# S5 parameter arithmetic moved from GpSimd to VectorE, its sign copies to ScalarE

## The chip, the cores and the metric

The kernel runs on the 8 cores of one Trainium2 chip. A core has a matrix engine (PE, TensorE), three engines for elementwise work (DVE is VectorE, ACT is ScalarE, POOL is GpSimd), a queue engine (SP, SyncE) that issues transfers, and 16 DMA engines. Each engine runs its own list of instructions in order; they meet only at semaphores. The metric is the device time in microseconds of the slowest core.

## The reference

One layer of an encoder runs on a prompt of 1024 tokens and a sample of 512. Only its S5 branch matters here:

```
h = x + W_o( sig(g_s5) * S5branch(xn) + sig(g_conv) * ConvBranch(xn) )     xn = RMSNorm(x)
h = h + CrossAttn(RMSNorm(h), RMSNorm(mem));  h = h + SwiGLU(RMSNorm(h));  final RMSNorm
S5, for each of 2 directions x 32 groups, with 64 complex states and 16 channels:
    dt    = exp(log_dt)          A_bar = exp(A * dt)          (complex)
    B_bar = ((A_bar - 1) / A) * B
    h_t   = A_bar * h_(t-1) + B_bar u_t ;   y_t = Re(C h_t)
```

A_bar, its powers up to 8 and B_bar depend on weights alone. They are small arrays: 128 partitions (64 states, real and imaginary halves) x 64 columns (2 directions x 32 groups), and 8 or 16 times that for the powers and for B_bar.

## The kernel before

Each core takes 208 tokens of its own and computes the S5 states of the rest of its sequence, up to 816 columns, too. The work is one list of 150 weight slots, each 128 x 1024 of weights in float32 (`STAGES`, line 60): keys (slots 0 to 7), values (8 to 15), u (16 to 19, the S5 input projection), conv (20 to 31), gate (32 to 47), co, glu, wo, q, xo, gate-up and down. For most slots a weight is split in two: ACT copies a rounded high part (`hi`, WHI<-WR), DVE subtracts for the low part (`lo`, WLO<-WR,WHI), and PE multiplies with both. DVE's `lo(n + 2)` stands in tick n of its own loop over the slots (line 1514 on), so PE can't begin slot n + 2 before DVE has come through tick n. The same loop of DVE carries in its ticks: `key_out` (2 to 8), `x_tile` (2, 4, 5, 7, 8, 10, 11, 13, X_TICKS), which makes RL and sums squares in XACC, `x_norm` (16), `u_out` (17 to 20), two `v_table` in each of 17, 18 and 19, `chunk_powers` (20), then eight S5 ticks (21 to 28, S5_TICKS) and the scan. The names below are of this loop: a tick is one pass of it.

S5 runs in four parts. The parameters (line 529 on) are POOL's before the change: `exp_range`, `step`, `angles`, `magnitude`, `factors`, `powers`, `b_bar` and `signed_powers`, a chain in which nearly each instruction waits for the one before it. ScalarE makes the sines in between (tick 3). From B_bar (tiles BBX, BBY) and the signed powers (PVR, PVI) come 16 V tables (tile VN): POOL makes ten, DVE six (ticks 17 to 19). POOL then makes W tables (WQ), the first two of which need nothing else. `u_out` writes the projected input to UB, SP stores it and loads it back reordered as U (`u_store`, `u_load`), and from U and V tables PE makes chunk states (`s5_states`, S5 ticks); DVE and POOL fold them with `fold_straight` (TERMS, on DVE), `fold_turned` (TERMS, on POOL) and `fold_sum`. `chunk_powers` makes the powers ER, EI that both folds need.

PE's results go round four banks: result r waits until r - 4 has been taken (`free`). Results of the u stage are three to a slot (own tokens, two halves of the rest) and are taken by `u_out`. So PE can begin the long products of slot u2 only when `u_out(1)` has taken its first, and u1 has the same tie to `u_out(0)`. In DVE's order `u_out(1)` stands behind the first two V tables.

Of the kernel before, what the change touches and what calls it, by code (L numbers as in the profile page):

```python
# [131 lines left out]
def build(nc, io, scratch):  # L132
# [222 lines left out]
    def _(pool):  # L355
# [10 lines left out]
        def together(*made_now):  # L366

            for ins in made_now:
                ins.then_inc(S("pool_step"), 1)
            made[0] += len(made_now)  # L370
            pool.wait_ge(S("pool_step"), made[0])

        def mul(out, a, b):
            return nc.gpsimd.tensor_tensor(out, a, b, ALU.mult)

        def ts(out, a, s1, s2, op0, op1=None):
            then(nc.gpsimd.tensor_scalar(out, a, s1, s2, op0, op1) if op1 is not None
                 else nc.gpsimd.tensor_scalar(out, a, s1, None, op0))  # L378

        def add_scaled(out, a, s, cut):  # L380
            ts(cut, a, s, None, ALU.mult)
            tt(out, out, cut, ALU.add)

        A_RE, A_IM, DT, AR, AI, CR, CI, CIS, E, X9, X10, X11, X12, X13, X14, X15 = (PA[:, j, :] for j in range(16))

        def exp_range(x):

            ts(X12, x, 0.5, -87.0, ALU.mult, ALU.max)
            ts(X12, X12, 88.0, None, ALU.min)
            ts(X13, X12, LOG2E, ROUND + 127.0, ALU.mult, ALU.add)  # L390
            ts(X14, X13, -(ROUND + 127.0), None, ALU.add)
            add_scaled(X12, X14, -LN2_HI, X15)
            add_scaled(X12, X14, -LN2_LO, X15)
            ts(X13.bitcast(I32), X13, -ROUND, 2.0 ** 23, ALU.add, ALU.mult)

        def exp_series(out):

            terms = 9
            ts(X15, X12, 1.0 / math.factorial(terms), None, ALU.mult)
            for n in range(terms - 1, 0, -1):  # L400
                ts(X15, X15, 1.0 / math.factorial(n), None, ALU.add)
                tt(X15, X15, X12, ALU.mult)
            ts(X15, X15, 1.0, None, ALU.add)
            tt(X15, X15, X13, ALU.mult)
            tt(out, X15, X15, ALU.mult)

        def step():

            exp_series(DT)
            together(mul(AR, A_RE, DT), mul(AI, A_IM, DT))  # L410

        def angles():

            ts(X11, AI, 1.0 / (2 * math.pi), ROUND, ALU.mult, ALU.add)
            ts(X11, X11, -ROUND, None, ALU.add)
            for turn in TWO_PI:
                add_scaled(AI, X11, -turn, X12)
            ts(AI, AI, 3.1415925, -3.1415925, ALU.min, ALU.max)
            nc.gpsimd.tensor_scalar(X9, AI, 1.0, None, ALU.mult).then_inc(S("angles"), 1)
            nc.gpsimd.tensor_scalar(X10, AI, 0.5, None, ALU.mult).then_inc(S("angles"), 1)  # L420

        def magnitude():
            exp_range(AR)
            exp_series(E)

        def factors():

            pool.wait_ge(S("consts_in"), 7 * 16)
            pool.wait_ge(S("sines"), 2)
            together(mul(X10, X10, X10), mul(AI, E, X9))  # L430
            ts(X10, X10, -2.0, 1.0, ALU.mult, ALU.add)
            together(mul(AR, E, X10), mul(X14, AI, A_IM), mul(X13, AI, A_RE))
            ts(X11, AR, -1.0, None, ALU.add)
            together(mul(X9, X11, A_RE), mul(X15, X11, A_IM))
            together(nc.gpsimd.tensor_tensor(X9, X9, X14, ALU.add), nc.gpsimd.tensor_tensor(X13, X13, X15, ALU.subtract))
            pool.wait_ge(S("inverse"), 1)
            together(mul(CR, X9, INV[:]), mul(CI, X13, INV[:]), nc.gpsimd.tensor_scalar(PR[:, 1], AR, 1.0, None, ALU.mult),
                     nc.gpsimd.tensor_scalar(PI[:, 1], AI, 1.0, None, ALU.mult), nc.gpsimd.memset(PR[:, 0], 1.0),
                     nc.gpsimd.memset(PI[:, 0], 0.0))
            ts(CIS, CI, plus, None, ALU.mult)  # L440

        plus, minus = sgn[:, 0:1], sgn[:, 1:2]

        def raise_powers(re, im, k, n, cut):

            a, b = (e[:, 1:n + 1] for e in (re, im))
            c, d = (e[:, k:k + 1].to_broadcast([P, n, GD]) for e in (re, im))
            t1, t2, t3, t4 = (t[:, 0:n] for t in cut)
            together(mul(t1, a, c), mul(t2, b, d), mul(t3, a, d), mul(t4, b, c))
            together(nc.gpsimd.tensor_tensor(re[:, k + 1:k + n + 1], t1, t2, ALU.subtract),  # L450
                     nc.gpsimd.tensor_tensor(im[:, k + 1:k + n + 1], t3, t4, ALU.add))

        def powers():
            for k in (1, 2, 4):
                raise_powers(PR, PI, k, k, [CUTA[:, j] for j in range(4)])

        def signed_powers():

            for out, src, n, sign, down in ((PVR, PR, C, 1.0, 0), (PVI, PI, C, plus, 0),
                                            (PWR, PR, NPOW, 1.0, 1), (PWI, PI, NPOW, -1.0, 1)):  # L460
                for d in range(2):
                    a = src[:, 0:n, d * GROUPS:(d + 1) * GROUPS]
                    nc.gpsimd.tensor_scalar(out[:, 0:n, d * GROUPS:(d + 1) * GROUPS], a[:, ::-1] if d == down else a,
                                            sign, None, ALU.mult).then_inc(S("powers_made"), 1)
            nc.gpsimd.tensor_scalar(LR[:], PR[:, C], 1.0, None, ALU.mult).then_inc(S("powers_made"), 1)
            nc.gpsimd.tensor_scalar(LI[:], PI[:, C], minus, None, ALU.mult).then_inc(S("powers_made"), 1)

        def b_bar(d):
            cr, ci = (a[:, d * GROUPS:(d + 1) * GROUPS].unsqueeze(2).to_broadcast([P, GROUPS, GP]) for a in (CR, CIS))
            if d == 0:  # L470
                pool.wait_ge(S("bc_in"), 64)
            together(mul(CUTB[0][:], BY[:, d], ci), mul(BBX[:, d], BX[:, d], cr),
                     mul(CUTB[1][:], BX[:, d], ci), mul(BBY[:, d], BY[:, d], cr))
            nc.gpsimd.tensor_tensor(BBX[:, d], BBX[:, d], CUTB[0][:], ALU.add).then_inc(S("bb_made"), 1)
            nc.gpsimd.tensor_tensor(BBY[:, d], BBY[:, d], CUTB[1][:], ALU.subtract).then_inc(S("bb_made"), 1)
            pool.wait_ge(S("bb_made"), 2 * (d + 1))
# [1236 lines left out]
```

## Time and profile before

| | us |
|---|---|
| median of 3 runs | 637.46 (636.68 to 637.96) |
| span of the profiled execution, slowest core (core 7) | 630.2 |
| spans of the 8 cores | 622.2 to 630.2 |
| around the span (median less span) | 7.3 |
| PE busy | 538.5 (85%) |
| DVE busy | 451.7 (72%) |
| POOL busy | 304.0 (48%) |
| ACT busy | 266.7 (42%) |

The page gives the profiled execution by its span, 630.2 us from the first instruction to the last; what lies around the span is taken as the 7.3 us to the median. The page shares the chain that ended last as PE 50%, DVE 23%, POOL 15%. All of POOL's share lies in the first 106 us: these are the parameters. Times in rows are microseconds from the start of the span, durations of single groups of instructions in nanoseconds where the row says mean ns.

### The profile page before, as it was taken

What the parts mean: (1) busy time and instruction counts of PE and PEld (TensorE: products, weight loads), DVE (VectorE), ACT (ScalarE), POOL (GpSimd) and SP (SyncE); (2) the same over time, 40 slices, a digit from 0 to 9 for tenths busy, and PEclk for the clock granted to TensorE, in tenths of its full rate; (3) what the DMA queues carried; (4) which work ended last, traced back from release to release, by engine and by line L of the source; (5) the groups of instructions that cost most, each with busy time, mean ns of one, the idle gap of its engine ahead of it and who ended that gap; (6) DMA issues with size and microseconds to landing.
All of it is one profiled execution on the core that took longest, in us unless ns stands there. A gap on an engine that the chain in (4) does not pass through costs nothing.

```text
span 630.2 us, 9455 instructions; the slowest of 8 cores (622.2 to 630.2 us)
## 1 busy us (share of the span) xinstructions
PE 538.5 (85%) x3524; PEld 517.7 (82%) x3524; DVE 451.7 (72%) x732; ACT 266.7 (42%) x461; POOL 304.0 (48%) x308
## 2 busy tenths in 40 slices
...
GB/s 226 337 242 310 66 94 32 60 125 188 215 35 84 33 68 153 183 214 68 93 76 101 211 177 152 218 134 101 117 213 212 236 224 216 222 222 216 231 134 54
DMA packets 33469, 99.15 MB, mean 157 GB/s; under 512 B 4688, under 2 KB 11088, under 8 KB 33424
## 3 DMA queue, kind: packets, MB, share of 16 engines
...
## 4 chain that ended last, share of the span: by engine, by line
PE 50%; DVE 23%; POOL 15%; issue 4%; DMA 3%; ACT 3%; SPq 0%; DVEq 0%; POOLq 0%; ACTq 0%
PE bank L613 17%; PE bank L616 8%; PE bank L649 6%; POOL PA L378 4%; PE bank L603 3%; PE bank L604 3%; PE bank L605 3%; POOL PA L364 3%; DMA WR<-W_all 3%; DVE CUTE L1233 2%; PE bank L750 2%; DVE UB L1319 2%; DVE CUTV L1233 2%; PE bank L771 1%; DVE S L1391 1%
## 5 line engine op out<-in xcount | busy, mean ns | idle before, releaser
L1223 DVE TENSOR_TENSOR WLO<-WR,WHI 128x1024 fp32r<-128x1024 f32 x118 | 147.6, 1256 | 16.5 <-ACT WHI L973 16.3
L973 ACT ACTIVATE WHI<-WR 128x1024 fp32r<-128x1024 f32 x118 | 123.3, 1051 | 46.3 <-DMA WR<-W_all 25.7
L649 PE MATMUL bank<-XF,WR 128*128 128x208 f32 (+1 forms) x512 | 99.8, 351 | 11.2 <-DVE TG L1429 5.3
L649 PEld LDWEIGHTS bank<-XF,WR 128*128 128x128 f32 x512 | 93.2, 196 | 14.8 <-issue 13.9
L613 PE MATMUL bank<-HNP,WHI 128*128 128x416 f32 x352 | 104.3, 366 | 0.0
L616 PE MATMUL bank<-HNP,WLO 128*128 128x208 f32 x352 | 84.1, 259 | 0.0
L574 POOL TENSOR_TENSOR SUMS<-SUMS,SQS 128x208 f32<-128x208 f32 x20 | 28.6, 1428 | 100.8 <-ACT SQS L1032 100.8
L616 PEld LDWEIGHTS bank<-HNP,WLO 128*128 128x128 f32 x352 | 67.0, 190 | 0.0
L613 PEld LDWEIGHTS bank<-HNP,WHI 128*128 128x128 f32 x352 | 63.1, 188 | 0.4
L364 POOL TENSOR_TENSOR AC<-UP,RB 128x208 f32<-128x208 f32 x22 | 33.0, 1501 | 55.9 <-DVE UP L1493 55.9
L973 ACT ACTIVATE VT<-bank 128x512 f32<-128x512 f32 x16 | 9.6, 598 | 117.1 <-PE bank L731 117.1
L613 PE MATMUL bank<-ACTP,WHI 128*128 128x416 f32 x176 | 52.6, 367 | 0.0
L616 PE MATMUL bank<-ACTP,WLO 128*128 128x208 f32 x176 | 43.8, 256 | 0.0
L561 POOL TENSOR_TENSOR CO<-CO,G 128x208 f32<-128x208 f32 x8 | 6.8, 870 | 72.5 <-DVE CO L1540 72.5
L603 PE MATMUL bank<-RH,WLO 128*128 128x408 f32 x64 | 23.6, 369 | 20.6 <-DVE UB L1319 20.6
L1127 ACT ACTIVATE G<-TG,bgate 128x208 f32<-128x208 f32 x16 | 7.5, 468 | 70.3 <-DVE TG L1429 70.2
L750 PE MATMUL bank<-U,VT 128*128 128x128 f32 x128 | 22.7, 333 | 13.6 <-DVE TERMS L1375 13.6
L514 POOL TENSOR_TENSOR TERMS<-SWAP,EI 128x408 f32<-128x408 f32 x16 | 22.0, 1389 | 25.1 <-ACT SWAP L973 12.4
L616 PEld LDWEIGHTS bank<-ACTP,WLO 128*128 128x128 f32 x176 | 33.6, 191 | 0.0
L973 ACT ACTIVATE PART<-bank 128x208 f32<-128x208 f32 x52 | 17.8, 341 | 37.2 <-PE bank L613 37.1
L603 PE MATMUL bank<-MN,WLO 128*128 128x256 f32 x64 | 20.6, 322 | 14.6 <-DVE MN L1220 9.9
L613 PEld LDWEIGHTS bank<-ACTP,WHI 128*128 128x128 f32 x176 | 32.5, 188 | 0.1
...
## 6 DMA issues: line engine op xcount, KB each, us to landing
WR<-W_all SPq DMA_DIRECT2D x150, 512.0 KB, 4.5
...
U<-scratch_U SPq DMA_DIRECT2D x4, 920.0 KB, 9.4
...
```

The source lines that it names most:

```text
L364: then(nc.gpsimd.tensor_tensor(out, a, b, op))
L378: else nc.gpsimd.tensor_scalar(out, a, s1, None, op0))
L514: nc.gpsimd.tensor_tensor(TERMS[i % 2][:, :, :, 1, :], SWAP[i % 2][:], fold_powers(EI, i), ALU.mult).then_inc(S("turned_terms"), 1)
L574: nc.gpsimd.tensor_tensor(SUMS[:], SUMS[:], SQS[k % 2][:], ALU.add).then_inc(S("summed"), 1)
L603: mm(out, w[1], x[0], start=first, stop=False)
L613: return mm(out[:, 0:2 * OWN], w[0], x.rearrange("p h t -> p (h t)"), start=first, stop=last)
L616: return mm(out[:, 0:OWN], w[1], x[:, 0], start=False, stop=False)
L649: last = mm(bank(r)[:, 0:width], WR[n % RAWS][:, c * P:(c + 1) * P], x(k), start=k == 0, stop=k == len(cols) - 1)
L750: last = mm(PS[6 + i % 2][:, j * ROWS:(j + 1) * ROWS], VT[i % 2][:, j * P:(j + 1) * P], U[:, QUAD * q + j, d * RC:d * RC + ROWS], start=Tr ...
L973: return nc.scalar.activation(out, in_, ACT.Copy, scale=scale)
L1223: return V.tensor_tensor(out, full, part.bitcast(F32), ALU.subtract)
L1233: return V.tensor_tensor(out, a, b, ALU.mult)
```

## The change

The parameter functions go from POOL's program to DVE's and are spread over DVE's ticks 0, 1, 3, 5, 6, 7 and 9 (PARAM_TICKS), each behind `lo(n + 2)` and ahead of `x_tile`. A product and a sum that POOL made with two instructions become one (`scalar_tensor_tensor`). ScalarE makes the signed copies of the powers: those for the V tables in its tick 7, those for the W tables in tick 10, and it makes the sines in tick 2 instead of 3. POOL's first work is now the V tables, which wait for `bb_made` and `input_powers`. Nothing else moves.

```diff
+PARAM_TICKS = (0, 1, 3, 5, 6, 7, 9)
@@ POOL
-        pool.wait_ge(S("params_in"), 48)
-        exp_range(DT)
-        step()
-        angles()
-        magnitude()
-        factors()
-        powers()
-        for d in range(2):
-            b_bar(d)
-        signed_powers()
-        pool.wait_ge(S("powers_made"), 10)
+        pool.wait_ge(S("bb_made"), 4)
+        pool.wait_ge(S("input_powers"), 4)
         pool.wait_ge(S("mem_lo"), KT)
...
         pool.wait_ge(S("c_signed"), 1)
+        pool.wait_ge(S("output_powers"), 4)
         w_table(W_POOL[0])
@@ ACT
+        def input_powers():
+            act.wait_ge(S("powers_raised"), 2)
+            for out, src, scale, down in ((PVR, PR, 1.0, 0), (PVI, PI, sgn[:, 0:1], 0)):
...
+            copy(LR[:], PR[:, C]).then_inc(S("chunk_steps"), 1)
+            copy(LI[:], PI[:, C], sgn[:, 1:2]).then_inc(S("chunk_steps"), 1)
+        def output_powers():
+            act.wait_ge(S("bb_made"), 4)
...
-            if n == 3:
+            if n == PARAM_TICKS[1] + 1:
                 act.wait_ge(S("angles"), 2)
...
+            if n == PARAM_TICKS[4] + 1:
+                input_powers()
+            if n == PARAM_TICKS[6] + 1:
+                output_powers()
@@ DVE
+        def exp_range(x):
+            ts(X12, x, 0.5, -87.0, ALU.mult, ALU.max)
+            ts(X12, X12, 88.0, None, ALU.min)
+            ts(X13, X12, LOG2E, ROUND + 127.0, ALU.mult, ALU.add)
+            ts(X14, X13, -(ROUND + 127.0), None, ALU.add)
+            for part in (LN2_HI, LN2_LO):
+                then(stt(X12, X14, -part, X12, ALU.mult, ALU.add))
+            ts(X13.bitcast(I32), X13, -ROUND, 2.0 ** 23, ALU.add, ALU.mult)
+        def exp_series(out):
+            terms = 9
+            ts(X15, X12, 1.0 / math.factorial(terms), None, ALU.mult)
+            for n in range(terms - 1, 0, -1):
+                then(stt(X15, X15, 1.0 / math.factorial(n), X12, ALU.add, ALU.mult))
+            then(stt(X15, X15, 1.0, X13, ALU.add, ALU.mult))
+            tt(out, X15, X15, ALU.mult)
...
+            for tick, made in zip(PARAM_TICKS, (step_sizes, angles, magnitudes, factors, powers)):
+                if n == tick:
+                    made()
+            for d in range(2):
+                if n == PARAM_TICKS[5 + d]:
+                    b_bar(d)
             if n in X_TICKS:
                 x_tile(X_TICKS.index(n))
```

On DVE, in ticks 0 to 2, two weight splits and the norm of the keys stood in a row before (WLO is the low part of a weight, NTM and RM belong to the norm):

```order
L1223 TENSOR_TENSOR WLO_59<-WR_51,WHI_55 128x1024
L1223 TENSOR_TENSOR WLO_57<-WR_52,WHI_53 128x1024
L1213 TENSOR_TENSOR NTM<-RM 128x256
L1220 SCALAR_TENSOR_TENSOR NTM<-bank,NTM 128x256
L1216 TENSOR_SCALAR NTM<-NTM 128x256
L1247 TENSOR_TENSOR RM<-RM,NTM 128x256
L1313 TENSOR_TENSOR KEYS<-bank,RM 128x256 x2
```

Now the first exponential and the two products behind it (`step_sizes`, tick 0) stand between the two splits (PA holds the parameters):

```order
L1128 TENSOR_TENSOR WLO_59<-WR_51,WHI_55 128x1024
L1121 TENSOR_SCALAR PA<-PA 128x64
L1122 TENSOR_SCALAR PA<-PA 128x64
L1121 TENSOR_SCALAR PA<-PA 128x64
L1122 TENSOR_SCALAR PA<-PA 128x64
L1125 SCALAR_TENSOR_TENSOR PA<-PA 128x64 x2
L1121 TENSOR_SCALAR PA<-PA 128x64
L1122 TENSOR_SCALAR PA<-PA 128x64
L1125 SCALAR_TENSOR_TENSOR PA<-PA 128x64 x9
L1118 TENSOR_TENSOR PA<-PA 128x64
L1138 TENSOR_TENSOR PA<-PA 128x64 x2
L1128 TENSOR_TENSOR WLO_57<-WR_52,WHI_53 128x1024
```

Twenty instructions of 64 columns now stand between the two splits, and eight (the angles) between the second split and the norm; tick 3 has the second exponential, tick 5 the factors, tick 6 the powers, and ticks 7 and 9 one direction of B_bar each.

On POOL, the end of the parameters and the first V table before (PVR to LI are the signed copies, VN the V tables):

```order
L474 TENSOR_TENSOR BBX<-BBX,CUTB_88 128x512
L475 TENSOR_TENSOR BBY<-BBY,CUTB_89 128x512
L463 TENSOR_SCALAR PVR<-PR 128x8x32 x2
L463 TENSOR_SCALAR PVI<-PI,sgn 128x8x32 x2
L463 TENSOR_SCALAR PWR<-PR 128x9x32 x2
L463 TENSOR_SCALAR PWI<-PI 128x9x32 x2
L465 TENSOR_SCALAR LR<-PR 128x64
L466 TENSOR_SCALAR LI<-PI,sgn 128x64
L364 TENSOR_TENSOR VN<-BBX,PVR 128x512
L364 TENSOR_TENSOR CUTP<-BBY,PVI 128x4x128
L491 TENSOR_TENSOR VN<-VN,CUTP 128x512
```

POOL's list now, from its first instruction on:

```order
L1694 MEMSET const-float32-0.0 128x1
L1694 MEMSET const-float32-1.0 128x1
L1694 MEMSET const-bfloat16-1.0 128x1
L1694 MEMSET const-uint8-127 128x1
L355 UNCONDITIONAL_BRANCH
L365 ISA
L365 TENSOR_TENSOR VN<-BBX,PVR 128x512
L365 TENSOR_TENSOR CUTP<-BBY,PVI 128x4x128
L380 TENSOR_TENSOR VN<-VN,CUTP 128x512
```

POOL has nothing ahead of the V tables any more; its order from there on is as it was.

On ACT the six copies for the V tables and the scan (PVR, PVI, LR, LI) stand behind the x tile of its tick 7 and ahead of the high part that DVE needs in tick 8; the four for the W tables (PWR, PWI) stand behind the x tile of tick 10.

## Rows read from the trace of the kernel before

**Rows 1.** Waits, first 300 us: engine line waited for: us in total, times, longest

```profile
DVE VN L1233 <- POOL LI L466: 18.3, 1, 18.3
...
PE bank L603 <- DVE UB L1319: 20.6, 1, 20.6
```

**Rows 2.** DVE timeline: start us, us, engine line op out<-in [idle before <-releaser]

```profile
18.89 2.48 DVE L1223 TENSOR_TENSOR WLO<-WR,WHI 128x1024 fp32r<-128x1024 f32 x2
...
33.82 1.27 DVE L1223 TENSOR_TENSOR WLO<-WR,WHI 128x1024 fp32r<-128x1024 f32 x1 [4.57 <-ACT WHI L973]
...
52.51 1.26 DVE L1223 TENSOR_TENSOR WLO<-WR,WHI 128x1024 fp32r<-128x1024 f32 x1 [0.77 <-ACT WHI L973]
...
71.39 0.38 DVE L1213 TENSOR_TENSOR NTX<-RB 128x210 f32<-128x210 f32 x1 [3.02 <-ACT RB L992]
...
81.48 1.64 DVE L1223 TENSOR_TENSOR WLO<-WR,WHI 128x1024 fp32r<-128x1024 f32 x1
83.04 0.52 DVE L1319 TENSOR_TENSOR UB<-bank,RB 128x208 f32<-128x208 f32 x1
...
86.42 1.55 DVE L1223 TENSOR_TENSOR WLO<-WR,WHI 128x1024 fp32r<-128x1024 f32 x1
106.25 1.63 DVE L1233 TENSOR_TENSOR VN<-BBX,PVR 128x512 f32<-128x512 f32 x1 [18.28 <-POOL LI L466]
...
115.66 0.51 DVE L1319 TENSOR_TENSOR UB<-bank,RB 128x208 f32<-128x208 f32 x1
...
142.85 0.11 DVE L1353 MEMSET ER<- 128x64 f32 x1
...
165.25 0.36 DVE L1337 TENSOR_TENSOR XC<-bank,RB 128x210 f32<-128x210 f32 x1
```

**Rows 3.** DVE timeline where POOL has no arithmetic running

```profile
158.74 0.69 DVE L1233 TENSOR_TENSOR CUTE<-ER 128x512 f32<-128x512 f32 x1
...
162.60 0.22 DVE L1233 TENSOR_TENSOR CUTE<-ER 128x64 f32<-128x64 f32 x1
...
241.24 0.23 DVE L1213 TENSOR_TENSOR TURN<-TURN,S 128x64 f32<-128x64 f32 x1
241.50 0.23 DVE L1394 TENSOR_TENSOR TURN<-TURN,S 128x64 f32<-128x64 f32 x1
```

**Rows 4.** Weight splits of DVE at 430 to 500 us: duration ns min/median/max

```profile
L1223 DVE TENSOR_TENSOR WLO<-WR,WHI x25: 1205/1216/1661, 430.9 to 498.7; 128x1024 fp32r<-128x1024 f32 x25
```

**Rows 5.** POOL timeline, columns as in rows 2

```profile
85.83 1.07 POOL L374 TENSOR_TENSOR CUTB<-BX,PA 128x512 f32<-128x512 f32 x1
86.85 2.05 POOL L374 TENSOR_TENSOR BBY<-BY,PA 128x512 f32<-128x512 f32 x1
...
106.23 1.10 POOL L364 TENSOR_TENSOR VN<-BBX,PVR 128x512 f32<-128x512 f32 x1
...
141.98 1.10 POOL L364 TENSOR_TENSOR VN<-BBX,PVR 128x512 f32<-128x512 f32 x1
...
145.69 1.10 POOL L364 TENSOR_TENSOR VN<-BBX,PVR 128x512 f32<-128x512 f32 x1
```

**Rows 6.** PE timeline, columns as in rows 2

```profile
67.21 3.06 PE L649 MATMUL bank<-XF,WR 128*128 128x208 f32 x16
...
116.21 0.71 PE L603 MATMUL bank<-RH,WLO 128*128 128x408 f32 x1 [20.56 <-DVE UB L1319]
...
126.68 2.98 PE L649 MATMUL bank<-XF,WR 128*128 128x208 f32 x16
129.35 0.50 PE L603 MATMUL bank<-RH,WLO 128*128 128x408 f32 x1
...
138.46 5.86 PE L649 MATMUL bank<-XF,WR 128*128 128x210 f32 x32
```

**Rows 7.** Window 35 to 41: busy of PE PEld DVE ACT POOL, PEclk, DMA share, GB/s

```profile
35.00:41.00 6.00, 5.86 (x28) 5.86 (x29) 5.97 (x7) 5.30 (x8) 5.50 (x7) 0.52 0.67 162
```

**Rows 8.** DMA issues: out<-in engine op xcount, KB each, median us to landing

```profile
U<-scratch_U SPq DMA_DIRECT2D x4, 920.0 KB, 9.4
```

More of the change, by code:

```diff
@@ L364, in tt @@
             then(nc.gpsimd.tensor_tensor(out, a, b, op))
[L366 to L460, printed above, removed]
-                for d in range(2):
[L462 to L476, printed above, removed]
@@ L1249, in _, with raise_powers @@
         plus, minus = sgn[:, 0:1], sgn[:, 1:2]
-        def raise_powers(re, im, k, n, cut):
+        def raise_powers(re, im, k, n, cut, done=None):
             a, b = (e[:, 1:n + 1] for e in (re, im))
@@ L1256, in raise_powers @@
             together(mul(t1, a, c), mul(t2, b, d), mul(t3, a, d), mul(t4, b, c))
-            together(V.tensor_tensor(re[:, k + 1:k + n + 1], t1, t2, ALU.subtract),
-                     V.tensor_tensor(im[:, k + 1:k + n + 1], t3, t4, ALU.add))
+            raised = (V.tensor_tensor(re[:, k + 1:k + n + 1], t1, t2, ALU.subtract),
+                      V.tensor_tensor(im[:, k + 1:k + n + 1], t3, t4, ALU.add))
+            if done is None:
+                together(*raised)
+                return
@@ new lines, in raise_powers @@
+            for ins in raised:
+                ins.then_inc(S(done), 1)
+        A_RE, A_IM, DT, AR, AI, CR, CI, CIS, E, X9, X10, X11, X12, X13, X14, X15 = (PA[:, j, :] for j in range(16))
+        def exp_range(x):
[6 more added lines that the diff above has]
+            ts(X13.bitcast(I32), X13, -ROUND, 2.0 ** 23, ALU.add, ALU.mult)
@@ new lines, in angles, with magnitudes @@
+        def angles():
+            ts(X11, AI, 1.0 / (2 * math.pi), ROUND, ALU.mult, ALU.add)
+            ts(X11, X11, -ROUND, None, ALU.add)
+            for turn in TWO_PI:
+                then(stt(AI, X11, -turn, AI, ALU.mult, ALU.add))
+            ts(AI, AI, 3.1415925, -3.1415925, ALU.min, ALU.max)
+            V.tensor_scalar(X9, AI, 1.0, None, ALU.mult).then_inc(S("angles"), 1)
+            V.tensor_scalar(X10, AI, 0.5, None, ALU.mult).then_inc(S("angles"), 1)
+        def magnitudes():
+            exp_range(AR)
+            exp_series(E)
@@ new lines, in factors @@
+        def factors():
+            dve.wait_ge(S("consts_in"), 7 * 16)
+            dve.wait_ge(S("sines"), 2)
+            together(mul(X10, X10, X10), mul(AI, E, X9))
+            ts(X10, X10, -2.0, 1.0, ALU.mult, ALU.add)
+            together(mul(AR, E, X10), mul(X14, AI, A_IM), mul(X13, AI, A_RE))
+            ts(X11, AR, -1.0, None, ALU.add)
+            together(mul(X9, X11, A_RE), mul(X15, X11, A_IM))
+            together(V.tensor_tensor(X9, X9, X14, ALU.add), V.tensor_tensor(X13, X13, X15, ALU.subtract))
+            dve.wait_ge(S("inverse"), 1)
+            together(mul(CR, X9, INV[:]), mul(CI, X13, INV[:]), V.tensor_scalar(PR[:, 1], AR, 1.0, None, ALU.mult),
+                     V.tensor_scalar(PI[:, 1], AI, 1.0, None, ALU.mult), V.memset(PR[:, 0], 1.0), V.memset(PI[:, 0], 0.0))
+            ts(CIS, CI, plus, None, ALU.mult)
```

34 lines of the change are left out of this document (32 added, 2 removed).

## The prediction

> **What bounds the kernel now.** I read the waits first, then the timelines of DVE, POOL and PE for the first 170 us, where all that the change touches lies. Two waits stand out [rows 1]: DVE waits 18.3 us for LI, POOL's last parameter copy, and PE waits 20.6 us for a UB that stands behind the V tables on DVE. The chain is: POOL's parameters to 106.25, then DVE without a gap to 165.25, where the first S5 tick begins with XC [rows 2]. So two lists decide when S5 starts: POOL's until 106.25 and DVE's behind it. What follows (eight S5 ticks and the scan) has the same instructions in both kernels. The difference in total time is therefore how far XC at 165.25 moves, and I carry the sum to there. But DVE isn't idle ahead of its wait. Between 18.89 and 88.0 it makes the weight splits that PE needs, and the change puts the new work exactly there.
>
> **DVE, ticks 0 to 9: what is added.** A dependent 64-column instruction of DVE takes 0.26 (241.24 to 241.50), six of 512 columns 3.86 (158.74 to 162.60) [rows 3]. By the code 50 steps of the parameters wait for the one before: 50 x 0.26 = 13.0. Another 14 stand in groups that wait once; no row has them alone, they lie between 0 and 0.26, and I take 0.15: 2.1. The powers are groups of six at 64, 128 and 256 columns, on a line from 1.1 (64) to 3.86 (512): 1.1 + 1.5 + 2.3 = 4.9. B_bar is twelve of 512: 7.7. Sum 27.7. The steps on immediates and the fused ones aren't in a row by themselves at 64 columns; at 0.20 or 0.30 instead of 0.26 the sum is 25 or 30.
>
> **What it takes away there.** From 18.89 to tick 10 at 52.51 DVE took 33.6. Of this 6.0 was idle: 4.57 and 0.77 [rows 2], 0.67 by a smaller wait. The 4.57 was ScalarE waiting for POOL's angles ahead of a weight's high part, and goes: DVE has the angles by about 28. POOL's small instructions also cost DVE some: two splits take 1.27 and 1.26 [rows 2] where the later ones take 1.21 [rows 4], and up to 1.6 there; I take 1.6 in all for the stretch. Its own work is thus 26.0, and tick 10 comes at 18.9 + 26.0 + 27.7 = 72.6, not 52.5. No wait for PE, a weight or x is added: their loads are asked for by instructions that come later too.
>
> **The new contention.** From 72.6 POOL runs V tables beside ticks 10 to 16. The two timelines show what that means [rows 2, 5]. The split at 86.42 takes 1.55, since it gets through only when POOL's CUTB (from 85.83, 1.07) is done, and POOL's next, BBY at 86.85, takes 2.05 instead of 1.07 since it waits for the split. In the V tables of both engines the two go strictly by turns: DVE's six instructions take 9.41 from 106.25 to 115.66 [rows 2], against 3.86 alone, 0.93 more for each. UB, which reads a bank, isn't held: 0.51 at 115.66 with POOL busy and 0.52 at 83.04.
>
> The Trainium skill ("SBUF — State Buffer", section "Who interferes with whom") has it that a DVE instruction with two SBUF inputs and a GpSimd one that reads SBUF take one port in turn, and the later blocks for all of the other's time. By that rule the price would be POOL's full 1.1 us an instruction, not 0.93: 13 in place of 11 below. The 9.41 here is nearer 0.93.
>
> Ticks 10 to 15 hold twelve such instructions (six splits, three RL, three XACC), 13.1 of work. A large one has not been seen beside a V table, only beside smaller POOL work: 0.34 more (86.42, against 1.21) is the low end, 1.1 the high end. I take 0.93, since back-to-back instructions meet POOL every time: 11.2. Tick 15 ends at 72.6 + 13.1 + 11.2 = 96.9.
>
> **PE in between.** PE needs slot 15, then whole(u0), the sums and ScalarE's roots. Before, x_norm began 4.2 after PE's u0 (67.21 to 71.39) [rows 2, 6]. Split 15 is done at 88.8, split 14 at 86.8. PE, short of splits, runs its first microseconds after a gap at the lower clock: 0.52 in 35 to 41, which is 1.2 GHz, after 3.2 us of idling [rows 7]. I take 4.5 for slot 14 and 2.9 for slot 15: u0 at 94.2, x_norm at 98.4 (71.39 before).
>
> **x_norm to the V tables.** Up to u_out(0) DVE took 11.65 (71.39 to 83.04); of this 3.1 were turns of POOL's powers (the split at 81.48 took 1.64, against 1.21), so 8.5 is its own. Nine small instructions, two of 816 columns and a split now meet V tables; those that follow one which reads a bank lose half a turn. I count 9.7, so u_out(0) is at 116.6. With u_out(0), split 19 and its turn, 5.0, the first V table is at 121.6 (106.25 before).
>
> POOL by then: 12 instructions in ticks 10 to 15, 2 in the gap, 15 to here, of 36 that it has (ten V, two W tables). So the first pair of DVE's tables still meets it: 9.4, the measured time. u_out(1) comes at 131.0, not 115.66. POOL is through soon after, where it had V tables until 149.
>
> **The end.** In 115.66 to 165.25 lie 49.6 us of DVE, much of it turns with POOL. Alone the next table pairs take 3.9 each, and chunk_powers 11.5 by the line above (groups of six at 64, 128, 256, 512 and 64 columns, 9.9, and the smaller ones around them), where it took 22.4 (142.85 to 165.25). Now PE binds instead: u2's products wait for u_out(1)'s first result. At full clock they take 9.1 and u3 11.8 (126.68 to 138.46, of which 9.1 is from 129.35) [rows 6], in sum 20.9; before, with a slow start after the idling, 22.2 (116.21 to 138.46). So: 131.4 + 20.9 = 152.3, last UBs 1.5, chunk_powers 11.5: **165.3, against 165.25**. The 18.3 us wait, and 15 us of turns with POOL, are paid with 27.7 us of DVE's list and 20 us of new turns.
>
> Close behind is the U path: u_store and u_load (9.4) [rows 8] and PE's first two states would be done near 164.5, one microsecond ahead of their reader. It hides nothing, but a large gain of DVE's alone would end on it; PE's conv products moved by 14 us stand ahead of the states. ScalarE's ten copies lie in its slack, since it waits for DVE all through this stretch; if they came late, DVE's split in tick 8 would wait for them, a microsecond or two.
>
> The sum for the profiled execution is 630.2 + 0.0, and with the 7.3 around the span the median of the runs: 637.5.
>
> **Rivals.**
> (1) *Faster: the turns are cheap.* If a large instruction loses 0.34 as at 86.42, ticks 10 to 15 save 7, and of x_norm's 9.7 half goes, 5. The list ends at 90, PE's u0 and x_norm about 5 sooner, u_out(0) 10 sooner; then PE's u1 (10.5 after its gap), u2, u3 bind, and XC comes 8 to 10 us sooner: 628 to 629. With half of that, 633. For it: the row at 86.42. Against: DVE's next instruction was a wait there, and where it had more to do turns were strict.
> (2) *Slower: PE's clock.* If the gaps of PE in ticks 10 to 15 (a slot of 2.9 every 2 to 6 us) leave it at 1.2 GHz through slots 14 and 15 and u0, as in 35 to 41, these take 5.1, 5.1 and 5.8: x_norm at 104. POOL gets four instructions further meanwhile and the first pair pays 3 less: +3, 640.5. It decides as soon as PE is later than DVE's 96.9 by more than POOL's head start gives back. Dependent steps at 0.30 add 2 and more: 643.
> (3) *Neither side shows:* the start of S5 moves sooner, but u_load's landing and PE's states hold the first folds; the gain ends at 1 to 2 us, 636.
>
> **How the numbers follow.** My forecast is the balance, 637.5; a measurement of this kernel can tell about 0.2% (1.3 us) from no change. Balance within that bound, (3) in part: 0.23. Faster, by (1) wholly or in part, or by cheaper steps: 0.40. Slower, by (2), or by dearer steps or turns of 1.1: 0.37. The last terms are differences of large sums, each good to 2 or 3 us, so the middle case has no great share. Range 630 to 644: it leaves out the full form of (1) and the sum of all the dear ends.
>
> **What would show it.** Right: no DVE wait for POOL at 88; tick 10's split near 72; splits, RL and XACC of ticks 10 to 15 at about 2.0 each; XC near 165; chunk_powers near 11.5; PE waiting for WLO again and again in the first 90 us and for UB only briefly. Wrong at the turns: these instructions near 1.5. Wrong at the clock: PE at 0.5 through 85 to 100. Wrong altogether: ScalarE or DVE waiting long for `sines` or the signed powers, or DVE's 64-column steps far from 0.26.

## The result and the profile after

The changed kernel takes 641.3 us (median of 20 executions, the fastest 638.4). The kernel before took 637.6 us beside it (20 executions, the fastest 636.7). The ratio is 1.0047, interval 1.0031 to 1.0064. So the change costs 0.3 to 0.6 per cent. The range held the time. The forecast of no change (637.5, within 0.2 per cent) missed, and "faster", my largest chance at 0.40, missed by more; "slower" had 0.37.

Later runs met many executions in which some pairs of cores (0 and 1, 2 and 3, ...) had a lower clock, so beside the time I give the mean span, with its standard error, of the pairs whose mean granted clock was 0.92 or more (called undisturbed below), against the same of the kernel before in the same job.

First the timeline of DVE in the changed kernel, on its slowest core (core 3). The columns are those of [rows 2].

```profile
19.49 1.22 DVE L1128 TENSOR_TENSOR WLO<-WR,WHI 128x1024 fp32r<-128x1024 f32 x1
20.63 0.19 DVE L1121 TENSOR_SCALAR PA<-PA 128x64 f32<-128x64 f32 x1
...
22.52 2.30 DVE L1125 SCALAR_TENSOR_TENSOR PA<-PA 128x64 f32<-128x64 f32 x9
...
72.22 1.22 DVE L1128 TENSOR_TENSOR WLO<-WR,WHI 128x1024 fp32r<-128x1024 f32 x1
73.36 1.92 DVE L1125 SCALAR_TENSOR_TENSOR RL<-XS,gains,RH 128x816 fp32r<-128x816 f32 x1
75.20 2.13 DVE L1276 TENSOR_TENSOR XACC<-XACC,SQ 128x1026 f32<-128x1026 f32 x1
77.36 2.17 DVE L1128 TENSOR_TENSOR WLO<-WR,WHI 128x1024 fp32r<-128x1024 f32 x1
...
91.79 4.05 DVE L1128 TENSOR_TENSOR WLO<-WR,WHI 128x1024 fp32r<-128x1024 f32 x2
99.49 1.41 DVE L1118 TENSOR_TENSOR NTX<-RB 128x210 f32<-128x210 f32 x1 [3.66 <-ACT RB L873]
...
117.45 0.52 DVE L1302 TENSOR_TENSOR UB<-bank,RB 128x208 f32<-128x208 f32 x1
...
122.04 1.77 DVE L1138 TENSOR_TENSOR VN<-BBX,PVR 128x512 f32<-128x512 f32 x1
...
132.10 0.51 DVE L1302 TENSOR_TENSOR UB<-bank,RB 128x208 f32<-128x208 f32 x1
...
155.12 0.86 DVE L1302 TENSOR_TENSOR UB<-bank,RF 128x408 f32<-128x408 f32 x1 [2.82 <-PE bank L486]
...
156.64 0.11 DVE L1337 MEMSET ER<- 128x64 f32 x1
...
168.30 0.36 DVE L1320 TENSOR_TENSOR XC<-bank,RB 128x210 f32<-128x210 f32 x1
```

The wait of 18.3 us for LI of [rows 1] is gone. In its place stands the parameter work in ticks 0 to 9: tick 10's split is at 72.22, where it was at 52.51 [rows 2]. From there the same split that takes 1.22 alone takes 2.0 to 2.2, and RL takes 1.92 where it takes 1.06 alone. These are the turns with POOL, whose V tables now start at 72.39:

```profile
72.39 2.02 POOL L365 TENSOR_TENSOR VN<-BBX,PVR 128x512 f32<-128x512 f32 x1 [71.94 <-DVE BBY L1240]
...
167.92 2.93 POOL L403 TENSOR_TENSOR TERMS<-SWAP,EI 128x408 f32<-128x408 f32 x2 [34.45 <-DVE EI L1346]
```

POOL, which worked without a gap, now idles 72 us ahead of its tables and 34 us behind them. The work went from an engine that was full in this stretch to another that is full now: DVE's waits there, 18.3 and 6.0 us [rows 1, 2], are filled by the new steps and the new turns.

I follow four points on all cores, as means over the eight: XC (the begin of S5), TURN (the begin of the scan), TOTAL (the last norm) and the end.

| profile | XC | TURN | TURN to TOTAL | TOTAL to end | timed spans (undisturbed pairs), difference to before |
|---|---|---|---|---|---|
| before | 164.9 | 235.1 | 228.9 | 162.1 | |
| changed | 166.7 | 236.8 | 228.7 | 168.1 | |
| before, second profile | 165.3 | 235.3 | 231.8 | 162.1 | 626.3, +0.6 |
| changed, second | 165.1 | 237.6 | 229.8 | 162.2 | 629.0, +2.2 |
| changed, third | 166.8 | 239.2 | 229.5 | 162.2 | 629.1, +3.4 |

(The 231.8 has two cores at a clock of 0.81, shown with the last experiment.) The +0.6 of before against itself, with a standard error of 0.7, shows how far such differences can be trusted. At TURN the changed kernel is 1.7, 2.4 and 4.0 us late in three profiles, against 235.2 in both of before. That is the size of the measured 3.0 us (0.47 per cent of 637.6). The 6.0 us between TOTAL and the end in the first profile is another matter. Here are two stretches near the end, of the changed kernel's first profile and then of before (PEclk is the third column from the right):

```profile
460.00:500.00 40.00, 40.00 (x261) 39.83 (x260) 34.10 (x52) 28.11 (x51) 18.30 (x16) 0.94 0.66 219
...
580.00:620.00 40.00, 40.00 (x247) 39.93 (x247) 23.59 (x27) 20.54 (x29) 5.41 (x5) 0.89 0.56 185
```

```profile
460.00:500.00 40.00, 40.00 (x270) 39.76 (x269) 35.08 (x54) 28.49 (x52) 18.25 (x17) 1.00 0.72 220
...
580.00:620.00 40.00, 40.00 (x268) 39.77 (x266) 21.57 (x27) 18.69 (x28) 6.04 (x6) 1.00 0.51 170
```

PE is busy all the time in both, and the granted clock is lower in one. Whether the change has a part in that is one question for the experiments; the other is what lies between XC and TURN.

### The profile page after: what moved, and what is told of

Its sections match the earlier page's. It is cut to its first block, busy times and chain, and to the rows that moved or that the text cites. A ratio compares the mean times of both kernels' runs of the same rounds, so it can differ in the third digit from the quotient of the medians.

```text
span 638.0 us, 9435 instructions; the slowest of 8 cores (628.2 to 638.0 us)
## 1 busy us (share of the span) xinstructions
PE 556.0 (87%) x3524; PEld 531.3 (83%) x3524; DVE 471.5 (74%) x826; ACT 270.9 (42%) x471; POOL 221.2 (35%) x179
## 4 chain that ended last, share of the span: by engine, by line
PE 56%; DVE 31%; issue 5%; ACT 4%; DMA 3%; SPq 1%; DVEq 0%; ACTq 0%
PE bank L494 18%; PE bank L497 8%; PE bank L530 7%; PE bank L484 4%; PE bank L486 4%; PE bank L485 4%; DVE WLO L1128 4%; DMA WR<-W_all 3%; PE bank L631 2%; DVE XACC L1276 1%; PE bank L652 1%; DVE S L1375 1%; PE bank L622 1%; DVE S L1374 1%; PE bank L654 1%
## 5 line engine op out<-in xcount | busy, mean ns | idle before, releaser
L1128 DVE TENSOR_TENSOR WLO<-WR,WHI 128x1024 fp32r<-128x1024 f32 x118 | 151.8, 1290 | 11.9 <-ACT WHI L854 11.6
L530 PE MATMUL bank<-XF,WR 128*128 128x208 f32 (+1 forms) x512 | 104.0, 361 | 13.7 <-DVE TT L1330 3.9
L530 PEld LDWEIGHTS bank<-XF,WR 128*128 128x128 f32 x512 | 97.0, 203 | 17.7 <-issue 14.4
L494 PE MATMUL bank<-HNP,WHI 128*128 128x416 f32 x352 | 106.2, 371 | 0.0
L494 PE MATMUL bank<-ACTP,WHI 128*128 128x416 f32 x176 | 56.6, 387 | 0.0
L497 PE MATMUL bank<-ACTP,WLO 128*128 128x208 f32 x176 | 45.8, 268 | 0.0
L365 POOL TENSOR_TENSOR VN<-BBX,PVR 128x512 f32<-128x512 f32 x10 | 15.7, 1568 | 72.6 <-DVE BBY L1240 71.9
L497 PEld LDWEIGHTS bank<-ACTP,WLO 128*128 128x128 f32 x176 | 36.3, 206 | 0.0
L494 PEld LDWEIGHTS bank<-ACTP,WHI 128*128 128x128 f32 x176 | 35.1, 203 | 0.1
L1575 DVE COPY YC<-bank 26x512 f32<-26x512 f32 x8 | 5.4, 679 | 36.6 <-PE bank L654 36.6
## 6 DMA issues: line engine op xcount, KB each, us to landing
XR<-xT SPq DMA_DIRECT2D x1, 832.0 KB, 14.1
```

The costliest lines, as they stand in the source:

```text
L365: then(nc.gpsimd.tensor_tensor(out, a, b, op))
L494: return mm(out[:, 0:2 * OWN], w[0], x.rearrange("p h t -> p (h t)"), start=first, stop=last)
L497: return mm(out[:, 0:OWN], w[1], x[:, 0], start=False, stop=False)
L530: last = mm(bank(r)[:, 0:width], WR[n % RAWS][:, c * P:(c + 1) * P], x(k), start=k == 0, stop=k == len(cols) - 1)
L1128: return V.tensor_tensor(out, full, part.bitcast(F32), ALU.subtract)
```

## The experiments

**The changed kernel again**, unchanged.

> The changed kernel again, beside the others of this series. On record it was 641.3 against 637.6. Its first S5 tick (XC) came only 1.8 us later on the mean of the 8 cores (166.7 against 164.9), but the stretch from there to the end, which has the same instructions, took 466.9 against 461.3. In that stretch a granted clock of 0.81 appears behind 460 us, which the kernel before does not have. Theory A (the clock is a property of this kernel): 0.81 again behind 460, the rest from XC about 467, 641. Theory B (it was the chip or the hour): no 0.81, rest 461 to 462, total 638 to 639.

Measured: ratio 1.012 (0.9991 to 1.0249), too wide to say more; spans 629.0 +- 0.8 against 626.8 +- 0.2 of before. Clock 0.932 to 0.944, and no stretch at 0.81 in the last 180 us on any core, so the change doesn't always bring the 6.0 us. But XC to TURN takes 72.5 us, where before takes 70.2 and the first profile of the changed kernel 70.1. DVE and SP of core 0 show why:

```profile
152.30 4.85 SPq L309 DMA_DIRECT2D scratch_U<-UB  x8
157.25 10.49 SPq L317 DMA_DIRECT2D U<-scratch_U  x3
...
163.87 0.36 DVE L1320 TENSOR_TENSOR XC<-bank,RB 128x210 f32<-128x210 f32 x1
167.48 1.81 DVE L1359 TENSOR_TENSOR TERMS<-bank,ER 128x408 f32<-128x408 f32 x2 [3.25 <-issue]
```

XC is at 163.87, earlier than I said. But the first fold, TERMS, is 3.6 us behind it and not 0.3. By the program it waits for `u_stored1`, which the profile doesn't name ("issue"): TERMS lies in the bytes of UB1, which the stores of u_out(3) still read. They are asked for from 152.30. Before, they were asked for from 142.93 and TERMS came at XC plus 0.3 on all cores. Over the eight cores the gap is 0.7 to 3.9 us, 2.35 in the mean. Less the usual 0.3 that is 2.1 of the 2.3 us by which the stretch is longer.

**TERMS moved** away from UB1, so that nothing waits for the stores there:

```diff
-TERMS = [at(f"TERMS{n}", 149.25 + 3.25 * n, ...) for n in range(2)]
+TERMS = [at(f"TERMS{n}", kb, ...) for n, kb in enumerate((215, 138.75))]
 def fold_straight(i):   # and fold_turned
-    if i == 0: dve.wait_ge(S("u_stored1"), ...)
 def w_table(b):         # the first one of DVE, whose buffer lies in UB
+    dve.wait_ge(S("u_stored1"), ...)
```

> The changed kernel with the two TERMS buffers moved from under UB1 to the places of RK and RF (both read for the last time before), so that the first fold no longer waits for the stores of u_out(3). Theory A (the U stores, 15 us behind the last UB, are what the first straight fold of the changed kernel waits for): TERMS starts 0.3 us behind XC on every core instead of 1 to 3.3 us, the stretch from XC to TURN falls from 72.5 us (mean of the cores, changed kernel) to about 70.2, as before the change, and the spans of undisturbed cores fall by some 2 us against the changed kernel's. XC itself stays near 165. Rival B (the U load for the convolution, or the PE's states, hold the folds anyway): TERMS starts early but the stretch XC to TURN stays at 72 or more.

Measured: TERMS 0.28 or 0.29 us behind XC on all eight cores. But XC to TURN took 72.1 us in the mean of the eight, not the 70.2 that I expected: 68.5 to 72.4 on six cores, 78.2 and 75.8 on cores 4 and 5. PE and DVE of core 4 show what held it there, XC having begun at 164.11:

```profile
171.83 1.11 PE L610 MATMUL bank<-ident,VN 128*128 128x128 f32 x4 [7.03 <-DMA U<-scratch_U]
```

```profile
179.32 1.06 DVE L1356 TENSOR_TENSOR TERMS<-bank,ER 128x408 f32<-128x408 f32 x1 [4.92 <-ACT H L852]
```

PE waits 7.0 us for the second U load before its third state, and the second fold waits behind it. On the six other cores PE waited 2.1 to 3.8 us there, and the folds at most 2.6 us in all. So rival B of this run holds on two cores: the stores' wait is gone, and the load behind them holds the next fold. (The granted clock of core 4 over 164 to 235 was 0.83, against 0.90 on core 7; PE was busy for 58.7 us of it there and for 63.2 on core 7, so the lower clock may follow from the wait.)

Ratio 1.0035 (1.0011 to 1.006); spans 627.8 +- 0.4, 1.3 above before, where the unchanged one was 2.2 above. That the wait was for the stores is shown by the rows. The timed difference of 0.9 +- 1.0 us between the two, from two jobs, would not show it alone. What the wait costs is seen in the stretch over all profiles: the eight in which no core's gap was above 0.4 us took 69.5 to 70.9 from XC to TURN in the mean of the cores, the four with gaps (1.2 to 2.35 in the mean) 70.9 to 72.7; only the profile above, with the load's wait, stands outside.

**POOL's V tables held** until the first product of u_out(0), by one wait ahead of them:

```diff
+pool.wait_ge(evac, RES0["u"] + 1)
```

> The changed kernel, but GpSimd begins its V tables only when u_out(0) has taken its first result, so that ticks 10 to 16 of VectorE run without turns. Port theory: ticks 10 to 15 take 13 us instead of 23.6, x_norm's small steps 8.5 instead of 18, u_out(0) near 97 instead of 117; GpSimd's 36 table instructions then meet VectorE's V tables and part of chunk_powers; XC near 158 to 161 (168 in the changed kernel); total 633 to 635 if the later clock stays as in the changed kernel, 628 to 630 if it stays full. Rival (the turns cost no time that counts, PE binds): XC within 2 us of 168.

Measured, timeline of DVE on core 0:

```profile
73.56 1.22 DVE L1129 TENSOR_TENSOR WLO<-WR,WHI 128x1024 fp32r<-128x1024 f32 x1
74.70 1.06 DVE L1126 SCALAR_TENSOR_TENSOR RL<-XS,gains,RH 128x816 fp32r<-128x816 f32 x1
75.68 1.22 DVE L1277 TENSOR_TENSOR XACC<-XACC,SQ 128x1026 f32<-128x1026 f32 x1
...
91.45 0.38 DVE L1119 TENSOR_TENSOR NTX<-RB 128x210 f32<-128x210 f32 x1 [3.25 <-ACT RB L874]
...
100.73 0.52 DVE L1303 TENSOR_TENSOR UB<-bank,RB 128x208 f32<-128x208 f32 x1
```

Every instruction of ticks 10 to 15 is back at its time alone. The list from the split at 73.56 to u_out(0) takes 27.2 us, where it took 45.2 (72.22 to 117.45). XC is at 161.0 in the mean of the cores and the spans are 622.4 +- 0.4, 4.3 below before. So most of the 21 us of turns that I had counted are there. But of the 18 us saved on this list (core 0 against core 3) only 4 to 6 reach XC (165.1 and 166.7 in the changed kernel's profiles); the tables that were put off meet DVE's later work.

**PE paused** ahead of u1's long products, by a wait for 120 small ScalarE instructions in a row. I had counted on some 20 us of pause; it was 11 longer than the wait that stood there.

> The changed kernel, with PE held back ahead of u1's long products until ScalarE has made 120 one-column activations in a row, so that PE idles some 20 us there as it does in the kernel before. It delays XC by 12 to 18 us. Theory P (that idling buys the later clock): no 0.81 behind 460, rest from XC 461 to 462, total 649 to 654. Rival (the pause has nothing to do with it): 0.81 as in the changed kernel, rest near 467, total 654 to 660.

Measured, PE of core 0, which had waited 5.93 us at this place on core 3 of the changed kernel:

```profile
130.90 0.71 PE L485 MATMUL bank<-RH,WLO 128*128 128x408 f32 x1 [16.93 <-ACT scrap L1021]
```

Ratio 1.0343 (1.0259 to 1.0427). XC 176.6 in the mean, 11.5 later than in the second profile of the changed kernel (165.1), spans 640.9 +- 0.6, 14.1 above before. The first fold waits here too, 2.2 us behind XC in the mean. From u1 on PE's list goes into XC one to one, as the step "now PE binds" had it. The last 180 us ran at full clock with and without the rest, so the run says nothing on the clock.

**Both exponential series short** (their values become inexact), sixteen instructions of DVE fewer:

```diff
-terms = 9
+terms = 1
```

> The changed kernel with both exponential series cut from 9 terms to 1 (the values become inexact): 16 dependent SCALAR_TENSOR_TENSOR of 128x64 at 0.26 us fewer on VectorE, 4.1 us. Theory A (VectorE's list is what sets tick 10, the splits, x_norm, the u tables and XC): tick 10's WLO comes at 68.1 instead of 72.2, and XC 4 us earlier, about 161, spans 4 us shorter. Theory B (from tick 10 on it is the tensor engine's x sums, or POOL's V tables, that set XC): tick 10 moves by 4 but XC by less than 2.

Measured: tick 10's split at 68.4 in the mean of the cores (72.2 in the second profile of the changed kernel), XC 161.4 in the mean, 3.7 before the second profile's 165.1. Ratio 0.9971 (0.9952 to 0.9989); spans 623.0 +- 0.3, 3.5 below the kernel before. DVE's list is the price, at 0.26 us a step, nearly one to one.

**The kernel before with the same two series short on POOL.**

> The kernel before, with one term instead of nine in GpSimd's two exponentials, so that the parameters are inexact and ready some 25 us sooner. VectorE gets no new work. If the 18.3 us wait is worth what the prediction gave it: no wait of VectorE at 88, XC at 144 to 150 instead of 165. What it tells on the clock: theory P (PE's 20 us of idling at 95 to 116 buys the later full clock) expects 0.81 behind 460 us here too and a rest from XC of 465 or more, total 620 to 624; theory L (the loaded first 100 us of the changed kernel are what costs it) expects none, rest 461, total 616 to 619.

Measured: ratio 0.9812 (0.9753 to 0.9872). XC 152.7 in the mean, 12.2 earlier than in the kernel before; spans 614.9 +- 0.3, 11.9 below it. On core 1:

```profile
95.46 1.64 DVE L1233 TENSOR_TENSOR VN<-BBX,PVR 128x512 f32<-128x512 f32 x1 [2.53 <-POOL LI L466]
```

In the kernel before the same instruction of this core begins at 106.93, after a wait of 15.91 us for LI. It comes 11.5 us sooner, and XC follows, though not as far as the 144 to 150 that I had expected. So before the change it was POOL's list that set the start of S5. No core had 0.81 in the last 180 us.

**A split.** If each list alone sets XC, the parameters should be divided. step_sizes, angles and magnitudes (11.0 us) stay on DVE; factors, powers and b_bar go back to POOL, and ScalarE's signed copies stand later in its list:

```diff
-for tick, made in zip(PARAM_TICKS, (step_sizes, angles, magnitudes, factors, powers)):
+for tick, made in zip(PARAM_TICKS, (step_sizes, angles, magnitudes)):
# POOL's list:
+factors()
+powers()
+for d in range(2):
+    b_bar(d)
```

> A split of the parameter arithmetic: step_sizes, angles and magnitudes (fused, 11.0 us) stay on VectorE at ticks 0, 1 and 3; factors, powers and b_bar go back to POOL, input_powers and output_powers stay on ScalarE but wait for POOL. VectorE loses 15.4 of the 26.5 us that the change gave it; POOL starts its part near 39 us instead of behind its own exponentials and is through it near 76, where it was at 98 before the change. Theory A (before: POOL's chain held VN; changed: VectorE's list): both bounds recede, tick 10 near 57, VN near 90, XC near 152, spans about 13 us shorter than before the change, 614 to 618 on undisturbed cores. Rival B (PE's x and u work sets XC as soon as either is relieved): XC not under 160.

Measured: ratio 0.9874 (0.9851 to 0.9897), XC 156.9, spans 617.8 +- 0.5, 8.7 below before. Faster than both kernels, but XC came 5 us later than I said, and POOL shows why:

```profile
41.76 3.55 POOL L375 TENSOR_TENSOR PA<-PA 128x64 f32<-128x64 f32 x3
...
48.02 1.47 POOL L393 TENSOR_TENSOR PA<-PA 128x64 f32<-128x64 f32 x2
```

Three instructions of 64 columns take 3.55 us, 1.2 each. In the kernel before, while DVE waited for x's roots (to 71.39, [rows 2]), such ones started 0.25 us apart:

```profile
70.70 0.29 POOL L374 TENSOR_TENSOR CUTA<-PR 128x64 f32<-128x64 f32 x1
70.95 0.29 POOL L374 TENSOR_TENSOR CUTA<-PI 128x64 f32<-128x64 f32 x1
```

A turn costs POOL about as long as DVE's instruction is, here a split, an RL or an XACC of 1.1 to 1.3 us. My estimate had moved POOL's old durations to a place where DVE never stops.

**The split with TERMS moved too.**

> The split of the parameter arithmetic together with the moved TERMS buffers. If the U stores hold the first fold there too (they land about 15 us behind the last UB), XC as in the split, near 152, and XC to TURN 2 us shorter than in the split; if in the split the stores are hidden (XC to TURN 70.6 as in the short series), no difference within 1 us. Expected time 12 to 15 us under the kernel before.

Measured: ratio 0.9876 (0.9861 to 0.9892). XC 156.4, spans 617.5 +- 0.4 against 617.8: no difference, and 9.0 below before, not the 12 to 15 that I expected. In the split the last UB ends near 142, so the stores have landed before the fold anyway. These two are the best kernels of the study that compute the whole.

**B_bar alone on POOL**, with the V tables held and TERMS moved.

> A second split with what the runs showed: step_sizes to powers (19.0 us, short operations, which cost POOL up to 1.3 us each against VectorE) on VectorE, b_bar's twelve operations of 128x512 on POOL, POOL's V tables held until the first product of u_out(0), and TERMS moved. VectorE's tick 10 near 64.7 (72.2 less 7.5), POOL through b_bar near 75, x_norm without turns (8.5 us instead of 18), u_out(0) near 94 where the first split had 100.3, and from there 56.5 us to XC as in the first split. Theory A (the turns in x_norm are the rest of the bound): XC 150 to 152, spans 4 to 6 us below the first split. Rival B (the tensor engine's x tiles and ScalarE's splits hold x_norm at 83 and the held V tables come late for the folds): XC 154 to 157 or a wait of PE for VN, no gain over the first split.

Measured: ratio 0.9988 (0.9939 to 1.0036), XC 163.6, spans 624.9 +- 0.3, 0.7 below before. My 150 to 152 was wrong by 12. DVE and POOL of core 1:

```profile
59.42 2.08 DVE L1292 TENSOR_TENSOR XACC<-XACC,SQ 128x1026 f32<-128x1026 f32 x1
...
92.11 0.38 DVE L1133 TENSOR_TENSOR NTX<-RB 128x210 f32<-128x210 f32 x1 [4.28 <-ACT RB L888]
...
143.77 1.07 DVE L1153 TENSOR_TENSOR CUTE<-ER 128x64 f32<-128x64 f32 x1
144.76 0.21 DVE L1153 TENSOR_TENSOR CUTE<-EI 128x64 f32<-128x64 f32 x1
144.90 1.29 DVE L1153 TENSOR_TENSOR CUTE<-ER,EI 128x64 f32<-128x64 f32 x1
```

```profile
56.59 2.04 POOL L417 TENSOR_TENSOR BBX<-BX,PA 128x512 f32<-128x512 f32 x1
...
146.18 1.22 POOL L365 TENSOR_TENSOR WQ<-CX,PWR 128x576 f32<-128x576 f32 x1
```

B_bar's twelve instructions now run beside DVE's splits, and eleven of them take 1.8 to 2.3 us instead of 1.1: x_norm begins at 92.1, where I had counted on some 85. The held tables then move POOL's W tables beside chunk_powers, of whose first 64-column steps every second takes 1.07 to 1.29 us instead of 0.22; it lasts 19.6 us in place of 11.7. A turn isn't removed by moving an instruction, but moved to whatever DVE does then, and it hurts most beside short steps.

**Both kernels unchanged, in one job**, for the clock.

> The kernel before, unchanged, profiled in the same hour and on the same chip as the changed one. Theory A (a granted clock of 0.81 in the last 180 us, which the first profile of the changed kernel showed on all cores, belongs to the chip in that hour): here both kernels show it or neither does, and the stretch from Q to the end is 222.2 us in both, or longer in both. Theory B (it belongs to the change): the changed kernel shows stretches at 0.81 and the kernel before none. From XC to TURN some 70.2 us, XC near 165.

> The changed kernel, unchanged, beside it. Expected by the step that was missed (the first fold waits for the stores of u_out(3)): TERMS starts 1 to 3.5 us behind XC on some cores and right behind it on others, XC to TURN some 2 us longer than in the kernel before, undisturbed cores' spans 1.5 to 3 us longer, ratio 1.002 to 1.006. If the rival (no cost there, all of the loss in the clock) holds: ratio within 0.2% of 1 whenever neither shows 0.81.

Measured: the kernel before had 143 us at 0.81 on cores 6 and 7 and none elsewhere. The changed one had 145 to 163 us at 0.81 on cores 0 to 3 and none on the rest. So stretches at 0.81 come in either kernel, on some pairs of cores and not on others. In the last 180 us neither had any, so the 6.0 us of the first profile are left without a cause; the two later profiles exclude that the change always brings them. One number hints at the job: the timed executions of before beside that profile were some 5.5 us longer than its own profiled one (the section on why the prediction was right or wrong has the sum). No spans of them were kept, so this isn't shown.

With XC 166.8 and gaps of up to 3.0 us ahead of TERMS, the changed kernel's ratio was 1.0188 (1.0117 to 1.0258), but in each of its six executions at least one pair of cores had a clock of 0.90 to 0.91, so I don't take that size as the change's. Its undisturbed pairs, six in number, have spans of 629.1 +- 0.5, 3.4 above before.

All variants together, the spans each against before in the same job: they move with XC.

| kernel | XC to that of before (164.9) | spans to before |
|---|---|---|
| short series on POOL | -12.2 | -11.9 |
| split, TERMS moved | -8.5 | -9.0 |
| split | -8.0 | -8.7 |
| V tables held | -3.9 | -4.3 |
| short series on DVE | -3.5 | -3.5 |
| B_bar on POOL | -1.3 | -0.7 |
| before, second profile | +0.4 | +0.6 |
| TERMS moved | +0.8 | +1.3 |
| changed, second | +0.2 | +2.2 |
| changed, third | +1.9 | +3.4 |
| PE paused | +11.7 | +14.1 |

Both rows of the changed kernel and that of the pause stand above their XC, by 2.0, 1.5 and 2.4. The wait of the first fold, beyond the usual 0.3, is 2.1, 0.9 and 1.9 of that.

## Why the prediction was right or wrong

The walk through DVE's list held on the recorded core (3):

| step | predicted | measured |
|---|---|---|
| tick 10 | 72.6 | 72.22 |
| end of tick 15 | 96.9 | 95.8 |
| x_norm | 98.4 | 99.49 |
| u_out(0) | 116.6 | 117.45 |
| first V table of DVE | 121.6 | 122.04 |
| u_out(1) | 131.0 | 132.10 |
| u_out(1) to ER | 22.8 | 24.5 |
| chunk_powers | 11.5 | 11.7 |
| XC | 165.3 | 168.3 (mean of cores 166.7; second profile 165.1) |

- **Added steps.** 0.23 between steps on immediates (20.63, 20.85), 0.26 between fused ones (nine in 2.30). The seven pieces measure 26.5 where the sum was 27.7.
- **The turns.** 0.9 each for twelve instructions: RL 1.92 less 1.06, split 2.17 less 1.22. Rival (1), that they are cheap, is out: in ticks 10 to 15 only the first split took less than 1.9. The hold of POOL's tables showed the same from the other side.
- **PE's clock at the gaps.** Rival (2) isn't there in its full size: x_norm begins at 99.5 on this core, not at 104. But a part of it is, on four of the eight cores. From tick 10 to x_norm cores 0, 2, 4 and 5 take 25.6 us, as predicted (25.8), and cores 1, 3, 6 and 7 take 27.3. PE's whole(u0) makes the difference, here on core 3 and then on core 4, after the same gap:

```profile
93.89 4.74 PE L530 MATMUL bank<-XF,WR 128*128 128x208 f32 x16 [2.48 <-issue]
```

```profile
93.16 3.06 PE L530 MATMUL bank<-XF,WR 128*128 128x208 f32 x16 [2.48 <-issue]
```

  The granted clock of 94 to 97 was 0.60 on core 3 and 1.00 on core 4. So the term that gave 98.4 lacked 1.7 us on half of the cores, 0.85 in the mean. The rest of the spread of x_norm (97.1 on core 4 to 102.1 on core 6) was there at tick 10 already (71.45 and 74.80), and the two cores carry it to XC (163.6 and 169.5).
- **u_out(1) to ER, mis-sized by 1.7 on this core.** The 20.9 us for u2 and u3 stand at full clock. On cores 0 to 3 of that run the window 130 to 143 had 0.81, and PE shows it in its spacing:

```profile
132.67 0.50 PE L484 MATMUL bank<-RH,WLO 128*128 128x408 f32 x1 [0.45 <-DVE UB L1302]
133.00 0.38 PE L485 MATMUL bank<-RL,WHI 128*128 128x408 f32 x1
133.21 0.38 PE L486 MATMUL bank<-RH,WHI 128*128 128x408 f32 x1
...
146.20 0.34 PE L485 MATMUL bank<-RL,WHI 128*128 128x408 f32 x1
146.38 0.35 PE L486 MATMUL bank<-RH,WHI 128*128 128x408 f32 x1
```

  0.21 from one to the next for 47 of them, where it is 0.185 later: 1.2 us. In the second profile, at full clock, the stretch takes 23.1 on core 0, as predicted within 0.3.

- **The step that failed: the U path, "one microsecond ahead of their reader".** I followed it over u_load and PE's states. The first fold also waits for the stores themselves, since TERMS lies in the bytes of UB1, and that I hadn't seen. The last UB ended 10 us later than before (ER at 152 to 155 in the second profile, 142 to 144 before), and the first fold began at 165.1 to 169.5. That costs 2.1 us in the second profile, 0.9 in the third, nothing in the first, where the stores landed sooner (median 3.6 and 4.2 us after their issue on cores 0 and 4, 4.8 and 5.2 in the second; why isn't known); moving TERMS takes it away on all cores. With XC 1.8, 0.2 and 1.9 us late this gives 1.8 to 2.8 of the measured 3.0 us. The second U load, to which the prediction gave no term, is close behind: it held the second fold on two cores when TERMS had been moved.
- **"7.3 around the span" was wrong as well.** Wherever the spans of an execution are known, its time is 1.8 to 1.9 above the longest. The profiled execution of before thus took some 632.0 (an estimate, 630.2 and 1.8), and its timed ones some 5.5 more. The single number stood nevertheless, since I carried the difference to the median.
- **The chances.** I gave 0.40 to faster, for a row of 0.34 for a turn beside rows of 0.93, though I had written that DVE stopped behind the cheap one. And a gain and a loss weren't alike: 18 us less on DVE's list gave 4 to 6 us at XC, 11 us more on PE's gave 11.5. I had noted that a gain ends on the paths close behind, and should have put slower first. That XC came within 0.2 to 1.9 us of the place before, in the mean of the cores, is closer than terms good to 2 or 3 us each can promise, so part of it is luck.

## What to carry to other kernels

Moving work from an engine on the critical list to one that has the next list changes the time by the difference of two large sums; look for a division first. Here relief of POOL's list before the change was worth 12 us, relief of DVE's behind it 3.5 to 4.3, and dividing the work 9. Count the turns of DVE and POOL at their place, and ask for each moved instruction what stands beside it there: short dependent steps lose most. When a stage ends later, list every buffer that shares its bytes, not only its data's readers, and every load that follows.

## What the runs showed of the chip

Besides full clock and 1.2 GHz the granted clock stood at 0.81 for stretches. The cores of a pair had it together, at times for the same length: 143.1 us on both 6 and 7 in the second profile of before, 45.2 on both 2 and 3 in the last 180 us of the changed kernel's first profile. In the second profile of before it held one pair and not the die; in the third of the changed kernel it held the four cores 0 to 3 and none of the others. Here is the same window of core 4 and then of core 6 in the second profile of before, PE without a gap in both, columns as above:

```profile
290.00:330.00 40.00, 40.00 (x285) 36.07 (x283) 7.78 (x18) 12.00 (x17) 0.00 (x0) 0.98 0.23 79
```

```profile
290.00:330.00 40.00, 40.00 (x239) 34.88 (x238) 5.56 (x12) 9.79 (x15) 0.00 (x0) 0.79 0.20 66
```

The Trainium skill ("TensorE: Matmul & The Clock Gate", section "Seeing it yourself") has a peak-current limit take a whole die to 13/16. The height agrees, 13/16 being 0.8125; the extent doesn't here, since cores 4 and 5 of that die stayed near full clock.

A turn is worth a little less than what the other engine's instruction takes. A step of 0.22 us took 1.07 to 1.29 beside POOL's W table of 1.22, so 0.85 to 1.07 more, and the step behind it was free (0.21). For long ones back to back it was 2.17 for a split of 1.22, 0.95 more, beside V tables that take 1.1 alone [rows 5]. The Trainium skill ("SBUF — State Buffer", section "Who interferes with whom") has the later engine wait for all of the other's instruction. That is near, but both come out 0.15 us or more below the other's whole time.
